# Head norms of both halves of a key or query group in one piece, in the second chunk of the next group

## The diff under test

Both halves' sums of squares are made in one piece, in chunk 1 of the next group, half 0 in banks 0 and 1 and half 1 in banks 2 and 3 of `aux`. ScalarE takes both roots there, one after the other. VectorE's program is as before. The transposes of the value group, which use banks 2 and 3, gain a wait for the key group's roots, and the first query group's norms one for the value copies.

```diff
-                    if g >= N_Q or g == N_K or (g == N_KI and i == 0):
-                        j = 0 if g == N_KI else 1 + i if g == N_K else 3 + 2 * (g - N_Q) + i
-                        act.wait_ge(S.aux_ready, 13 * l + (1 if g == N_KI else 2 + i if g == N_K else 6 + 2 * (g - N_Q) + i))
-                        act.activation(pair(stage[:, 4 + i, :]), aux[:, 0:2, 0:HALF], ACT.Sqrt, scale=1.0 / (ID if g == N_KI else HD),
-                                       bias=eps[:, 0:1]).then_inc(S.std_ready, 1)
+                    if g == N_KI and i == 0:
+                        act.wait_ge(S.aux_ready, 13 * l + 1)
+                        act.activation(pair(stage[:, 4, :]), aux[:, 0:2, 0:HALF], ACT.Sqrt, scale=1.0 / ID, bias=eps[:, 0:1]).then_inc(S.std_ready, 1)
+                    if (g >= N_Q or g == N_K) and i == 1:
+                        for m in range(2):
+                            act.wait_ge(S.aux_ready, 13 * l + (2 + m if g == N_K else 6 + 2 * (g - N_Q) + m))
+                            act.activation(pair(stage[:, 4 + m, :]), aux[:, 2 * m:2 * m + 2, 0:HALF], ACT.Sqrt, scale=1.0 / HD,
+                                           bias=eps[:, 0:1]).then_inc(S.std_ready, 1)
...
+            def norms(l, g):
+
+                pe.wait_ge(acc_free[1], acc_set(l, g) + 1)
+                pe.wait_ge(acc_free[0], acc_set(l, g) + 1)
+                need(pe, S.std_ready, 11 * l + (1 if g == N_K else 3 + 2 * (g - N_Q)))
+                if g == N_Q:
+                    pe.wait_ge(S.v_taken, 2 * l + 2)
+                for m in range(2):
+                    fp32_pair(2 * m, ones, stage[:, 2 + m, :]).then_inc(S.aux_ready, 1)
...
                 if g == N_V:
+                    pe.wait_ge(S.std_ready, 11 * l + 3)
...
                 if 1 <= n <= N_GLU and i < 2 and half == 0:
-                    tile_extras(l, n - 1, i)
+                    if n - 1 == N_K or n - 1 >= N_Q:
+                        if i == 1:
+                            norms(l, n - 1)
+                    else:
+                        tile_extras(l, n - 1, i)
```

## What the kernel has to compute

```python
def rms_norm(x, g):
    xf = x.astype(F32)
    y = xf * lax.rsqrt(jnp.mean(xf * xf, axis=-1, keepdims=True) + EPS)
    return (y * g.astype(F32)).astype(x.dtype)
...
zq, zk, zv, zqi, zki, zwi, zga, zglu, zgc, zmerge = split_in(h @ w_in)
q = rope(rms_norm(zq.reshape(b, t, N_HEADS, HEAD_DIM), q_norm_g), q_pos)
k = rope(rms_norm(zk.reshape(b, t, N_KV_HEADS, HEAD_DIM), k_norm_g), q_pos)
```

## Baseline

| what | value |
|---|---|
| median of three runs | 3351.36 us (3346.68 to 3354.12) |
| profiled execution: its time, its span | 3353.55 us, 3351.8 us |
| TensorE busy | 3278.9 us, 98% |
| VectorE, ScalarE, GpSimd busy | 1834.3, 995.8, 1235.1 us |
| 20 pieces of head norms, key and query, on TensorE (80 records) | 21.6 us busy, 392 ns each |
| pitch of a pair of ordinary matmuls | 0.25 us |
| granted TensorE clock around the change | 1.00 |

### Its profile

How to read it: one execution, slowest core, us unless ns; L and a number is a source line. 1 busy time by engine, 2 the same in 40 slices (tenths; PEclk the granted TensorE clock), 3 DMA queues, 4 the chain that set the end, 5 groups by cost and what they waited for, 6 DMA issues and landing times. The chain is left out here.

```text
span 3351.8 us, 65787 instructions
## 1 busy us (share of the span) xinstructions
PE 3278.9 (98%) x26742; PEld 3074.1 (92%) x26742; DVE 1834.3 (55%) x2448; ACT 995.8 (30%) x1349; POOL 1235.1 (37%) x508
## 2 busy tenths in 40 slices
PE   6899999999999999999999999999999999999998
PEld 3799989889999989999989999898999999899998
DVE  3234478988987343221124345799989854442211
ACT  3222232223542333221123222323235423332211
POOL 0233333446323333333323333345462243334433
PEclk8899999999999999999999999999999999999999
DMA  9854545656444995669984545366564469844454
GB/s 371 287 126 117 135 100 139 171 146 178 133 120 140 278 269 181 213 198 325 319 296 106 132 120 133 93 155 166 159 176 119 123 186 267 244 143 135 129 131 95
DMA packets 798522, 591.16 MB, mean 176 GB/s; under 512 B 362540, under 2 KB 742465, under 8 KB 792747
## 3 DMA queue, kind: packets, MB, share of 16 engines
q1 hardware_dynamic: 531266, 552.78, 54.0%
q10 hardware_dynamic: 266954, 34.19, 6.5%
HBM read 544.27 MB, written 116.39 MB: 197 GB/s over the span
## 5 line engine op out<-in xcount | busy, mean ns | idle before, releaser
L916 POOL TENSOR_TENSOR w_lo_t<-raw,w_hi_t 128x1024 fp32r<-128x1024 f32 (+1 forms) x472 | 1190.1, 2522 | 2092.6 <-ACT w_hi_t L930 2092.6
L1257 PE MATMUL acc<-act_hi,w_hi_t 128*128 128x272 f32 x6464 | 1370.7, 293 | 25.8 <-POOL w_lo_t L916 12.3
L1257 PE MATMUL acc<-act_hi,w_lo_t 128*128 128x272 f32 x6464 | 1340.9, 289 | 0.0
L1257 PE MATMUL acc<-act_lo,w_hi_t 128*128 128x272 f32 x6464 | 1336.6, 288 | 0.0
L1257 PEld LDWEIGHTS acc<-act_hi,w_hi_t 128*128 128x128 f32 x6464 | 1020.4, 189 | 81.8 <-issue 54.6
L1257 PEld LDWEIGHTS acc<-act_lo,w_hi_t 128*128 128x128 f32 x6464 | 1018.8, 189 | 0.0
L1257 PEld LDWEIGHTS acc<-act_hi,w_lo_t 128*128 128x128 f32 x6464 | 1013.3, 190 | 0.0
L930 ACT ACTIVATE w_hi_t<-raw 128x1024 fp32r<-128x1024 f32 (+1 forms) x472 | 496.6, 1052 | 1671.4 <-PE acc L1257 1647.7
L1865 DVE SCALAR_TENSOR_TENSOR conv<-conv,cw 128x512 f32<-128x512 f32 x240 | 234.6, 978 | 22.7 <-POOL w_lo_t L916 22.7
L1257 PE MATMUL acc<-m_hi,w_hi_t 128*128 128x272 f32 x1024 | 214.0, 290 | 0.0
L1257 PE MATMUL acc<-m_lo,w_hi_t 128*128 128x272 f32 x1024 | 211.3, 287 | 0.0
(11 more groups left out here) (258 smaller groups left out, 2318.4 us busy)
## 6 DMA issues: line engine op xcount, KB each, us to landing
raw<-in_w_in_dram SPq DMA_DIRECT2D x272, 512.0 KB, 3.9
ada_ring<-in_w_ada_dram SPq DMA_DIRECT2D x84, 512.0 KB, 6.6
ada_more<-in_w_ada_dram SPq DMA_DIRECT2D x72, 512.0 KB, 6.7
raw<-in_w_in_dram SPq DMA_DIRECT2D x136, 256.0 KB, 3.3
k_near<-in_cache_k_dram ACTq DMA_DIRECT2D x256, 128.0 KB
v_near<-in_cache_v_dram SPq DMA_DIRECT2D x256, 128.0 KB
k_ring<-k_near SPq DMA_DIRECT2D x64, 512.0 KB, 7.5
v_page<-v_near SPq DMA_DIRECT2D x64, 512.0 KB, 6.4
```

Of the source, the lines that this page charges most:

```text
L916: pool.tensor_tensor(w_lo_t[:, m % 2, :, 0:n], raw[:, m % 4, :, 0:n], w_hi_t[:, m % 2, :, 0:n].bitcast(F32), ALU.subtract).then_inc(S.w_lo, 1)
L1257: last = pe.matmul(acc[:, 2 * m + h, 0:HALF], w[:, c % 2, k, P * m:P * m + P], r[:, kt, h * HALF:(h + 1) * HALF], start=first and k == 0 a ...
```

## Measured

The kernel needs nearly the same time, 0.47% more.

The changed kernel takes 3365.67 us (median of five runs, 3362.94 to 3369.22) against 3350.13 us before (3346.68 to 3354.12). The ratio is 1.0047, 95% interval 1.0036 to 1.0057: it is slower by 15.5 us. Three of the five runs before are those of the page before, with their median of 3351.36 us. The profiled execution has a span of 3361.2 us; that of the kernel before had 3351.8 us.

A forecast was written before the change was run, and what follows sets the result against it. TensorE, busy 98% of the span, was taken to bound the kernel. Merging saved about nothing, and waits of some 4.3 us at the token turn in each of two layers, 8.6 us, gave 3360 us, range 3352 to 3365.

The forecast's parts named there:

- No gain from ten fewer pieces: On TensorE: a half's piece costs 0.91 us, four records at 0.23 us back to back, so merging gives about nothing.
- The other four groups hide the later norm: For key and the first three query groups half 0's later standard deviation hides, since the next eviction comes later.
- The end of the second rope: On VectorE after the last query group: half 1's rope, colliding with GpSimd's operation, ends at 394.0 to 394.5 us.
- The wait: At the turn of the tokens: TensorE waits some 4.3 us for the ropes in each of two layers.
- The other sum, for no collision with GpSimd: At the turn, without VectorE's multiply meeting GpSimd's operation: waits of 2.7 us in each layer, 3357 us.
- TensorE waits some 4.3 us there, in each of two layers: 8.6 us: At the turn of the tokens: the waits for the ropes add 8.6 us, giving 3360 us.
- The strongest case for not slower: TensorE's later waits on GpSimd, ScalarE and transfers shrink by the turn's loss: 3352 us; chances same 0.31, faster 0.05.

## Afterwards

### Why the prediction was wrong

The change made the kernel 15.5 us slower (3365.67 against 3350.13 us). The cause is a new wait of TensorE, once in each layer, and half the clock behind it. TensorE turns the keys to token order five half chunks behind the last query group, and that turn needs both of the group's ropes (VectorE's rotation, reciprocal and product for one half). With both norms in one late piece the second rope is done 4.2 us after TensorE arrives, and behind the wait its matmuls run at half the clock for 8 to 9 us. With the last group alone put back in two pieces the kernel took 3350.52 us; with the last group alone merged, 3367.81 us.

- **No gain from ten fewer pieces.** The prediction read 0.91 us for a piece of TensorE that sums the squares of one half, four records back to back, and so nothing to save. Right: the merged piece is 1.99 us of eight records at the same pitch, and with eight of ten pieces merged the time is that of before (ratio 1.0001, 0.9992 to 1.0010).
- **The other four groups hide the later norm.** Right, by the same run: only the last query group was put back in two pieces there.
- **The end of the second rope.** Forecast 394.0 to 394.5 us, measured 393.80 (392.53 + 1.27), for the reason given: one of VectorE's multiplies of two operands meets GpSimd's weight operation and ends about 0.6 us behind it (388.27 against 387.69 us). Three details were otherwise. The first multiply slipped in ahead at 384.73 (0.72 us) and the second was held, 2.91 us in place of 0.72, while GpSimd's took 2.82 in place of 2.39. So only one multiply was left behind GpSimd's operation, where the forecast had two. And the last product met GpSimd's next operation (390.87 to 393.21 us) and took 1.27 us where the forecast had 0.7. These offset each other in part, so the closeness of the sum is partly luck. The Trainium skill, "SBUF — State Buffer", section "Who interferes with whom", says that a VectorE instruction with two inputs in SBUF contends with a GpSimd instruction that reads SBUF, and that issue order decides which one blocks. The trace agrees: the multiply issued ahead of GpSimd's operation kept its 0.72 us while GpSimd's took 2.82, and the one issued behind it took 2.91. With the last group's norms half a chunk earlier, GpSimd's operation falls on the reciprocal, which has one input: 3.54 us, as in the other rows, and GpSimd's 2.40.
- **The wait.** Forecast 4.3 us in each layer, measured 4.21 and 4.20. The other sum, for no collision with GpSimd, does not come out: by the forecast's own terms the first multiply would end 2.3 us sooner, which leaves a wait of about 2.0 us and not 2.7, and 3355 us and not 3357. The collision happened, so this did not decide anything.
- **The step that failed: "TensorE waits some 4.3 us there, in each of two layers: 8.6 us".** It took the length of the wait for the whole cost, and had no term for TensorE's clock. In the changed kernel the granted clock fell to 0.50 during the wait and stayed there for 8 us after it in the first layer and 9 in the second, so that the turn's transposes took 2.40 us instead of 1.25. From TensorE's arrival at the turn to the next piece the rows show 7.9 and 8.4 us more than before: 16.3 us, about half of it wait and half of it slow matmuls. In two more profiles, of the changed kernel and of the one with only the last group merged, they show 15.8 and 16.8 us. This agrees with 15.5 measured.
- **The strongest case for not slower** was that later waits would shrink by what the turn loses. By the medians they did not: 15.5 us arrive at the end of the 16.3 that the rows show.

The split of the loss is less certain than its place. When the wait was filled with 3.83 us of dummy matmuls, the clock stayed at 1.00 at the turns and the stretch there cost 4.4 us more than before instead of 7.9 and 8.4, yet the whole kernel took 3363.4 us, in two sets of runs, only 2 us less than the changed one. The other 5 us went mostly to the clock elsewhere, as an estimate from the runs' mean granted clocks: that of ten runs each rose from 0.9896 to 0.9904 only, where the stretches at the turns alone were worth about 0.0030, and stayed below the 0.9915 of the kernel before. Why the clock falls more often elsewhere is open, and with it how much a kernel would gain from a kept clock. That the late rope at the turn is the cause of the whole loss is shown by another run: all ten pieces merged, but the last one half a chunk earlier, with no wait left, took 3351.15 us, the time of before (ratio 1.0000, 0.9991 to 1.0009).

Of the two clock levels the Trainium skill, "TensorE: Matmul & The Clock Gate", section "What's actually happening", says that the array runs at 1.2 GHz when it has been idle and at 2.4 GHz after sustained work. The trace agrees: the granted clock was 1.00 from 378 to 388 us, with TensorE busy 10.00 of 10.00 us, and 0.50 from 392 to 394, with 0.15 of 2.00 us busy. From 400 to 402 us, with TensorE back at work since 393.85, it was still 0.50.

### What to carry to other kernels

Merging small pieces of work on a saturated engine saves only what a piece costs beyond its own passes, so read that first from the pitch of the records; here it was nothing. What merging surely does is delay the earlier half, and that is harmless except where a consumer follows closely: look at the last group, not at the steady state. When a new wait appears on TensorE, read the granted clock behind it too, as the busy share won't show the slow matmuls. And judge a cure for the clock by whole runs: filling the wait kept the clock at 1.00 where it had fallen, and of 7 us by the rows 2 reached the end.

### What the runs showed of the hardware

- Around a wait of 4.2 us the granted clock went from 1.00 to 0.50. In the changed kernel's first profile it came back 8 us after TensorE had resumed in the first layer (393.85 to 402 us) and 9 us in the second; in its second profile it was 10 and 7 us, and there the clock fell within 1 us of TensorE's resuming. In the first profile the loss behind the wait, 3.7 and 4.2 us, was about as long as the wait.
- An fp32 matmul of 272 columns among ordinary ones costs two records of 0.23 us and nothing that can be seen for the change in either direction: the piece of two such matmuls adds 0.91 us, and the piece of four 1.84 us (from the pair at 378.38 us to that at 380.72, less two pitches of 0.25).
- The clock also fell with TensorE at work: in one profile of the filled kernel it was 0.50 from 1307 to 1310 us, with 3.00 of 3.00 us busy. It fell towards the end of 32 matmuls of 16 columns that took 4.20 us; the same piece in the kernel before took 3.64 us, with the clock at 1.00. What made the difference isn't shown.
